# Down weights of the later experts issued from ScalarE's DMA queue instead of SyncE's

### What does this kernel compute?

```python
def ec_moe(h, w_router, w_gate, w_up, w_down):
    ...
    gate, idx = lax.top_k(jnp.swapaxes(aff, 1, 2), cap)
    xs = jax.vmap(lambda hb, ib: hb[ib])(h, idx)
    a = jax.nn.silu(jnp.einsum('becd,edf->becf', xs, w_gate)) * jnp.einsum('becd,edf->becf', xs, w_up)
    out = jnp.einsum('becf,efd->becd', a, w_down) * gate[..., None].astype(h.dtype)
    return jax.vmap(lambda ob, ib: jnp.zeros((n, Dm), ob.dtype).at[ib.reshape(-1)].add(ob.reshape(-1, Dm)))(out, idx)
```

### What was edited?

From a layer's sixth expert on (`e` = 5 to 15), the two down loads leave SyncE's loop, and ScalarE issues them on its own queue, after it has waited for the end of `down` of the expert before and copied its half of the result. The slots, the sizes, the semaphores and the loads of the first five experts stay. SyncE no longer waits for `down_done` in this loop.

```diff
                 with sp.Fori(UNROLLED + 1, N_EXP) as e:
-                    for j in range(PIECES):
+                    for j in range(4):
                         used_up(layer, j, e - 1)
                         put(j, e)
...
-                with act.Fori(0, N_EXP - 1) as e:
+                def next_down(e):
+
+                    for j in range(2):
+                        s = (moe_first[layer] + 4 + j - 2 * EXTRA) % SLOTS
+                        src = w["w_exp_down_2"][layer, bass.ds(e + 1, 1), 512 * j:512 * j + 512, :]
+                        act.dma_start(ring[:, s * SLOT:(s + 1) * SLOT].rearrange("p (k n) -> p k n", n=D),
+                                      src.rearrange("e (p k) n -> p (e k) n", p=128)).then_inc(slot_full[s], 16)
+
+                with act.Fori(0, UNROLLED) as e:
                     gate_and_up(e)
                     down_rows(e)
+                with act.Fori(UNROLLED, N_EXP - 1) as e:
+                    gate_and_up(e)
+                    down_rows(e)
+                    next_down(e)
                 gate_and_up(N_EXP - 1)
                 down_rows(N_EXP - 1)
```

### What does the profiler show before the change?

One profiled execution on the slowest core, in us unless ns is written; L12 is line 12 of the kernel. 1 busy time (PEld: TensorE's weight loads), 2 busy tenths in 40 slices (PEclk: granted clock), 3 DMA queues, 4 the chain that ended last, 5 costly groups with the idle time before them and its releaser, 6 DMA issues.

```text
span 1770.6 us, 21809 instructions
## 1 busy us (share of the span) xinstructions
PE 1536.8 (87%) x8888; PEld 980.7 (55%) x8888; DVE 703.7 (40%) x1573; ACT 386.6 (22%) x681; POOL 55.3 (3%) x76
## 2 busy tenths in 40 slices
PE   6999999999999999999997777777799967777776
PEld 4554578888888867767543333334354433333333
DVE  3368667648899657675110100000351101010102
ACT  2322430121210124333221111111122211111111
POOL 1000000001110010001000000000000000000000
PEclk9999999999999999999998888888999988888889
DMA  9544915785739935216999999999999999999996
GB/s 363 195 157 160 340 68 199 274 319 196 280 113 394 383 112 187 102 48 258 388 428 428 428 429 429 429 428 429 410 428 414 426 429 428 428 429 429 428 429 282
DMA packets 111117, 572.07 MB, mean 323 GB/s; under 512 B 9221, under 2 KB 15493, under 8 KB 86217
## 3 DMA queue, kind: packets, MB, share of 16 engines
q1 hardware_dynamic: 110064, 569.34, 79.7%
q10 hardware_dynamic: 984, 1.79, 0.3%
HBM read 570.06 MB, written 1.05 MB: 323 GB/s over the span
## 4 chain that ended last, share of the span: by engine, by line
PE 62%; DMA 32%; DVE 3%; ACT 1%; issue 1%; SPq 1%; DVEq 0%; ACTq 0%
DMA ring<-in_w_exp_up_dram 29%; PE bank L514 18%; PE bank L1355 10%; PE bank L1029 9%; PE bank L1060 4%; PE bank L522 3%; DMA ring<-in_w_exp_down_dram 2%; PE bank L1385 2%; PE bank L1342 2%; PE bank L1395 2%; PE bank L1079 2%; PE bank L1435 2%; PE bank L679 1%; PE bank L733 1%; PE bank L689 1%; PE bank L1096 1%
## 5 line engine op out<-in xcount | busy, mean ns | idle before, releaser
L1355 PE MATMUL bank<-ring,arena 128*32 128x512 f32 x1792 | 258.8, 731 | 183.3 <-DMA ring<-in_w_exp_up_dram 182.9
L1355 PEld LDWEIGHTS bank<-ring,arena 128*32 128x32 f32 x1792 | 67.6, 130 | 370.6 <-issue 223.9
L2855 DVE COPY arena<-bank 128x256 f32<-128x256 f32 x32 | 13.6, 425 | 567.2 <-PE bank L1371 567.2
L1029 PE MATMUL bank<-hT,ring 128*128 128x256 f32 x704 | 153.5, 379 | 0.0
L1029 PEld LDWEIGHTS bank<-hT,ring 128*128 128x128 f32 x704 | 133.2, 190 | 20.4 <-issue 2.6
L2092 DVE SCALAR_TENSOR_TENSOR spare<-ring,spare 128x512 f32<-128x512 f32 x168 | 127.5, 759 | 5.0
L1385 PE MATMUL bank<-ring,arena 128*32 128x512 f32 x944 | 124.4, 662 | 4.7 <-DMA ring<-in_w_exp_down_dram 2.8
L2017 ACT COPY arena<-bank 128x512 f32<-128x512 f32 x32 | 33.4, 1044 | 423.8 <-PE bank L1355 423.8
L1395 PE MATMUL bank<-arena 128*128 128x256 f32 x512 | 119.0, 385 | 1.8 <-DVE arena L2868 1.8
L1395 PEld LDWEIGHTS bank<-arena 128*128 128x128 f32 x512 | 94.6, 190 | 41.4 <-issue 29.8
L514 PE MATMUL bank<-ring,hT 128*128 128x512 f32 (+1 forms) x288 | 113.5, 548 | 0.0
(11 more groups left out here) (396 smaller groups left out, 1648.0 us busy)
## 6 DMA issues: line engine op xcount, KB each, us to landing
ring<-in_w_exp_down_dram SPq DMA_DIRECT2D x58, 2048.0 KB, 18.8
ring<-in_w_exp_gate_dram SPq DMA_DIRECT2D x56, 2048.0 KB, 18.8
ring<-in_w_exp_up_dram SPq DMA_DIRECT2D x56, 2048.0 KB, 23.3
ring<-in_w_mod_dram SPq DMA_DIRECT2D x16, 2048.0 KB, 15.1
ring<-in_w_ada_dram SPq DMA_DIRECT2D x12, 2048.0 KB, 13.4
ring<-in_w_up_dram SPq DMA_DIRECT2D x10, 2048.0 KB, 13.0
ring<-in_w_in_dram SPq DMA_DIRECT2D x8, 2048.0 KB, 10.4
arena<-in_w_mod_dram SPq DMA_DIRECT2D x8, 2048.0 KB, 8.4
```

The source lines that it names most:

```text
L1029: ins = pe.matmul(b[:, 0:T], x[:, k, j * 128:j * 128 + 128], hT[:, k, 0:T], start=(k == 0), stop=(k == KD - 1))
L1355: ins = pe.matmul(bank[0][32 * q:32 * q + 32, :], xe[:, k * CAP:(k + 1) * CAP], xs[q // 2][:, o:o + 512], start=(k == 0), stop=(k == KD - ...
```

### How fast was the old version?

| | us |
|---|---|
| time, median of 3 runs | 1772.7 (1772.58 to 1773.04) |
| span of the profiled execution | 1770.6 |
| the profiled execution's own time | not given apart from these three runs |
| PE busy | 1536.8 (87%) |
| DVE busy | 703.7 (40%) |
| ACT busy | 386.6 (22%) |
| DMA, whole span | 572.07 MB, mean 323 GB/s |
| PE L1355 waits for up weights | 182.9 |
| ACT L2017 waits for PE L1355 | 423.8 |
| DVE L2855 waits for PE L1371 | 567.2 |

### Faster or slower?

Change in run time: +0.69%.

| | us |
|---|---|
| before, median of 4 runs | 1772.79 (1772.58 to 1773.04) |
| after, median of 4 runs | 1785.87 (1783.45 to 1787.23) |
| ratio after to before | 1.0069, 95% interval 1.0057 to 1.0081 |
| profiled execution after: its time, its span | 1785.72, 1783.9 |

A forecast was written before the change was run, and what follows sets the result against it. The prediction took the DMA engines as the bound, with middle experts costing nothing; 4.7 us more at a layer's end, with layer 0 passing its share on, made some 9 us together, so 1781.5 us, range 1773 to 1789 us.

The forecast's parts named there:

- the DMA engines set the pace: In the two expert stages: DMA engines busy 0.99 and 1.00, at 422 and 427 GB/s, while VectorE, ScalarE and TensorE wait for weights.
- the middle experts cost the same: In each layer's loop: a period of 29.46 us, six loads of 4.91 us, still closes, only later in phase.
- The strongest way to a faster kernel: Two queues may keep engines fuller: 2% more rate over 22 experts' 648 us gives about 1769 us; faster by over 0.2%: 0.13.
- Equal shares for the two queues: Down loads in their own queue share the engines equally, so gate and up arrive at half rate, 9.82 us a load.
- The landing of the last half: At a layer's end: the second gate and up half lands 12.3 us after the issue of the down loads.
- periods of equal length: In the experts' loop: each period 29.46 us, with 1.25 gate and up loads left when the next down loads are issued.
- alternate: In the experts' loop: alternating long and short periods could make the loss of some 9 us anything from 5 to 13.
- the 3.6 us of the sum: At a layer's end: the second half lands 3.6 us before the end of all loads, instead of 9.7.
- From landing to the down products 6.4 us: At a layer's end: 6.4 us, then down products of 2 x 1.92 us, ending 6.6 us after the last byte instead of 1.9.
- the 4.7 us each of the sum: At the end of each layer: down products end 6.6 us after the last byte instead of 1.9, 4.7 us more.
- layer 0 passes its share on: Between the layers: layer 0's loss reaches the end, as that stretch has a DMA share of 1.01 and ends with full buffers.
- the issues cost ScalarE nothing: In the experts' loop: ScalarE's new issues, like SyncE's two of 0.81 us, lie beside a full queue.

### Why was the prediction right, and what its sum left out?

The prediction was 1781.5 us (1773 to 1789), slower by some 9 us; the measurement is 1785.87 us, 13.1 us slower. The direction and the mechanism held; one term, TensorE's clock, was missing.

**The main cause.** At the end of each expert layer the last gate and up half lands late, because the down loads, which are needed after it, take half of the DMA engines on a queue of their own. In layer 1 TensorE starts on it 2.5 us before the last transfer ends (1758.25 and 1760.8 us), where it was 8.2 us before (1745.00 and 1753.2 us). With the down loads of the last expert alone put back on SyncE's queue the kernel took 1773.65 us against 1773.23 us before (ratio 1.0003, interval 0.9993 to 1.0012), though ten of the eleven moved experts of each layer stayed moved. With the last expert's alone moved it took 1791.18 us, more than with all of them.

**That the DMA engines set the pace and the middle experts cost the same: right.** From 1600 to 1700 us both kernels move 429 GB/s at a DMA share of 1.01. The strongest way to a faster kernel was that two queues might carry more; they carry the same. The Trainium skill, "DMA: Bandwidth & Descriptors", section "Issuing engines are not separate DMA queues", says that loads issued from several engines run on the same 16 DMA engines and that only issue time is saved. The traces agree, by the 429 GB/s of both kernels.

**Equal shares for the two queues: right.** While both had loads, from 1744 to 1758 us, ScalarE's queue took 52.1% of the engines' time and SyncE's 48.2%. The Trainium skill, "DMA: Bandwidth & Descriptors", section "Queues, rings and completion order", says that each engine goes round robin between the queues it has work for, a packet at a time. The nearly equal shares agree with it.

**The landing of the last half, 12.3 us after the issue of the down loads: mis-sized, at no cost.** It was 13.6 us in layer 0 and 15.0 us in layer 1 of the profiled run. The 12.3 us were worked out for periods of equal length, and the prediction itself expected that they would alternate; they did (37.5, 21.7, 36.4 us at first), and a layer's last period was a short one. That this explains the later landing was not tried: after last periods of 27.2 and 27.4 us the half started 15.0 and 13.6 us behind the issue. What the sum used was the order at the end, and that held in layer 1: all transfers end 2.5 us after TensorE starts on the half; the 3.6 us of the sum were counted to the moment when TensorE could use the last load, which in the kernel before lay 1.5 us behind the end of the transfers.

**From landing to the down products 6.4 us, so that they end 6.6 us after the last byte: this term was too small, by the clock.** The 6.4 us were read at the full clock, where the half takes 3.64 us. In the kernel after they were 8.62 us in layer 0 and 8.07 us in layer 1, because the half takes 5.89 and 5.34 us, 2.25 + 1.70 = 3.95 us more in all; the granted clock from 1750 to 1760 us is 0.75 where it was 1.00. A row that the prediction had used for a landing showed this price: the half of layer 1's expert 14 took 5.76 us behind a wait of 6.06 us. A third stretch at the lower clock, at the start of layer 1, cost 1.25 us more.

Added along the profiled runs, layer 0 loses 3.8 us and layer 1 4.0 us without the clock, a little under the 4.7 us each of the sum, and the clock 5.2 us: 13.0 of the 13.3 us between the spans. So the sum was somewhat high in what it had and missed the clock; that the time still fell into the range is in part luck and the width of the range. With products that nothing reads put into the wait, both halves took 3.64 us and the kernel 1781.63 us, 8.3 us over the kernel before, near the 9 us that the sum gave without the clock; as the half also started 1.6 us later behind the issue in one layer and 2.4 us earlier in the other, this nearness is not a measure of the clock alone.

**That layer 0 passes its share on: right.** With the change in layer 1 alone the kernel took 1778.61 us, 5.4 us more than before, so layer 0 gives the other 7.7 us, to within a few us. In the trace layer 1 then starts 7.3 us later, 1.25 us of it by the lower clock at its start. The DMA share falls to 0.59 between 1340 and 1350 us where it was 1.02: SyncE issues nothing from 1329.1 to 1343.3 us, and its next load goes out 3.7 us after layer 1's first gate and up products start, as it did before (1332.31 and 1336.01 us), so the loads cannot run further ahead of TensorE and the delay is not made up. The transfers end 7.6 us later.

**That the issues cost ScalarE nothing: borne out.** They mostly take 0.84 us a pair and are not late: at the two layers' ends they come 0.13 and 0.15 us after ScalarE's copy of the down results begins, where SyncE's came within 0.01 us of it. With ten of eleven of a layer's pairs kept on ScalarE the time was that of the kernel before.

### What carries over to other kernels?

Here a second DMA queue beside a full one brought no bandwidth (429 GB/s with either kernel); it changed the order of landing. Where the loads that it carries are needed later than those they then share the engines with, a steady loop can hide it and the end of the loop pays, as it did here, so look at what lands last there, and at what still has to run behind it. When a wait on the last chain grows, price the work behind it at the lower clock too; a row of the same products behind a like wait, elsewhere in the trace, gives the price.

### What did the runs show of the hardware?

- The two hardware queues shared the 16 engines 52.1% to 48.2% without any loss of rate (429 GB/s).
- What a wait of TensorE costs the next 32 products did not grow with the wait: behind 6.45 us they took 5.89 us, behind 7.79 us 5.34 us, and behind 2.46 us (layer 0, with the last expert's down loads put back) 5.34 us as well, while behind 2.27 us they took the 3.64 us of the full clock. In the slow ones the granted clock was 0.50, the 1.2 GHz level, as from 1757 to 1759 us. 5.78 us of unread products in the wait kept it at 1.00, the 2.4 GHz level.
- The lower clock can come back elsewhere on the chain: at the start of layer 1 the same products took 1.77 us at a granted clock of 0.51 where they had taken 1.06 us at 1.00, although that stretch already holds products that nothing reads.
- The kernel with two queues scatters more from run to run: 1783.45 to 1787.23 us in 4 runs, against 1771.98 to 1774.35 us in 14 runs of the kernel before on another chip. It is not seen with the last expert's down loads put back (1772.11 to 1774.85 us in 10 runs) nor with those alone moved (1790.24 to 1791.96 us in 4 runs). That the phase of the alternating periods at a layer's end makes it was not tried.
